# Where a unit's second scores, its products and its divisions stand in a hand-written instruction order

## The chip, the cores and the metric

The kernel runs on one core of a Trainium2 chip. A core has five engines that run at the same time, each through its own queue in order: TensorE (PE: matrix products; its weight loads are shown apart as PEld), VectorE (DVE), ScalarE (ACT), GpSimd (POOL), and SyncE (SP), which issues the transfers here. Engines wait for each other through semaphores. The metric is the device time of one launch in microseconds (us); less is better.

## The reference

One step of an encoder: 4 layers over 1024 prompt tokens and 32 decoded tokens with a past of 512, model width 1024, in float32. Each layer has one input projection that gives the mixer's columns, 4 memory query heads and a gate; then a mixer (layer 0 and 3: A, a banded attention with 12 heads and a learned bias; layer 1: B, differential attention with 6 double heads; layer 2: C, latent attention with 12 heads and a rotated key), attention over 256 memory rows, and the output projection.

```python
for i in range(DEPTH):
    h = _rmsnorm(x, norm_g[i])
    u = h @ (w_in_a, w_in_b, w_in_c)[kind][j]
    mix_u, mq, gate = u[..., :n_mix], u[..., n_mix:n_mix + MEM_W], u[..., n_mix + MEM_W:]
    br, st = _mixer_a(...) or _mixer_b(...) or _mixer_c(...)
    mo = _mem_attend(mq, mem_k[i], mem_v[i])
    y = jnp.concatenate([br, mo], axis=-1) * jax.nn.silu(gate)
    x = x + y @ w_out[i]
# every attention: p = softmax(q k^T * scale + bias or mask), o = p v
# B: p_diff = p[:, 0] - lam * p[:, 1], then an RMS norm of o
```

## The kernel before

Every float32 product is made of three products of split operands (a high and a low part of each, `PASSES`), so each weight, query, key, value and probability is split: ScalarE or VectorE writes the high part, VectorE or GpSimd subtracts it to get the low part.

A class `Plan` writes one list, `order`, and each engine's program walks through that same list and issues what it has to do for each entry. So the order of the list is the order in every engine's queue. The attention part of a layer is a stream of jobs: 2 memory jobs (M, a pair of heads each), then 6 mixer jobs. There are 12 jobs of kind A, 6 of B, 6 of C and 8 of M. A job has five units: four prompt units g0 to g3 with 256 queries each, as two tiles of 128 queries (M in the order 0, 1, 2, 3, the others 0, 2, 1, 3), and g4, the 32 decoded tokens, with one tile. In A the widths of the tiles in keys are 128 and 256 for g0, 384 and 512 for g1, 640 twice for g2 and g3; in B and C they go up to 768 (g2) and 896 and 1024 (g3); in M all are 256. What `method unit` puts in order for a unit `u` are these entries:

- `turn` (L1395, L965, L1184): TensorE transposes the probabilities of one chunk of keys into the bank `turned`, ScalarE copies them to `pt_split` and VectorE writes the remainder. The first one of a unit waits until both its tiles are divided.
- `pv` (L1425): the products of values and the turned probabilities of one chunk. It waits for the remainder.
- `S` (L1383, L1154, L956): scores of one tile of the **next** unit, `nxt`: products on TensorE, bias and row minimum on VectorE for two heads, exponentials on ScalarE. A tile wider than 512 keys uses both banks, and its products wait for the bias step of the tile before.
- `N` (L1166 to L1178): reciprocal of the sums and scaling of one tile of the next unit on VectorE, the division. For B it has another form (L1170 to L1174).
- `part` (L1362): a share of the products of a side, which is one of the projections that the next job needs. A side of M, A or B has 24 products with 352 columns. The last job of a stream has no sides beside it. After each weight's last side come a `wsplit` (ScalarE L915, GpSimd L1228) and a load, and for C a rotation `rot` (VectorE L1021 to L1024).
- `vt` (L1407, L974, L1192): turns of V; `conv` and `vconv` (L1136, L1141, GpSimd L1246, L1250): splits of the next job's operands and the cached values; `bprep`: bias of the next job; `evac` (L1208): the result of the previous unit times the gate; `bsum`, `bmul`: the norm of B.

Chunks are counted with `c`; their number is n. For A, n is 2, 4, 5, 5 and 1 for g0 to g4; for B 1, 2, 3, 4 and 1; for C 2, 4, 6, 8 and 1; for M 2 in each prompt unit and 1 for g4.

Of the kernel before, what the change touches and what calls it, by code (L numbers as in the profile page):

```python
# [194 lines left out]
class Plan:  # L195
# [158 lines left out]
            order.append(("bmul", last))  # L354

    def unit(self, u, prev, nxt, sides, jobs):

        order = self.order
        job, n = u.job, len(u.chunks)
        at = job.units.index(u)  # L360
        following = next((j for j in jobs if j.n == job.n + 1), None)
        parts = [[] for _ in range(n)]
        for i, s in enumerate(sides):
            own = list(range(n))[n * i // len(sides):n * (i + 1) // len(sides)] or [n * i // len(sides)]
            for p, c in enumerate(own):
                parts[c].append((s, p, len(own)))
        two = nxt is not None and len(nxt.tiles) == 2
        turns = [] if job is jobs[0] else list(range(len(V_TURNS[job.kind])))
        after_b = prev is not None and prev.job.kind == "B"
        if at == 4 and following is not None:  # L370
            order.append(("bprep", following))
        for c in range(n):
            self.turn(u, c)
            if c == 0:
                if prev is not None:
                    self.times_v(prev, len(prev.chunks) - 1)
                    order.append(("evac", prev))
                if nxt is not None:
                    self.scores(nxt, 0)
                if at == 0 and turns:  # L380
                    self.v_turn(job, 0)
                if at == 0 and following is not None:
                    order.append(("kload", following))
                if at == 3 and following is not None:
                    order.append(("bload", following))
                if parts[0]:
                    self.part(*parts[0][0])
                if two:
                    self.scores(nxt, 1)
                for x in parts[0][1:]:  # L390
                    self.part(*x)
                if n == 1 and nxt is not None:
                    order += [("N", nxt, t) for t in range(len(nxt.tiles))]
                if at == 1 and job is not jobs[0] and job.kind in "AB":
                    order.append(("vconv", job))
            else:
                if c == 1 and n > 2 and nxt is not None:
                    order.append(("N", nxt, 0))
                self.times_v(u, c - 1)
                if c == 2 and two:  # L400
                    order.append(("N", nxt, 1))
                if at == 3 and following is not None and c in (1, 3 if n > 4 else 2):
                    order.append(("conv", following, 0 if c == 1 else 1))
                for x in parts[c]:
                    self.part(*x)
            if after_b and c == min(1, n - 1):
                self.sum_of_squares(prev)
            if after_b and c == min(3, n - 1) and n != 2:
                order.append(("bmul", prev))
            if at == 0 and len(turns) > 1 and c == min(1, n - 1):  # L410
                self.v_turn(job, 1)
            if at == 1 and c < len(turns) - 2:
                self.v_turn(job, c + 2)
            if at == 1 and c == n - 1 and following is not None:
                order.append(("vload", following))
        if n == 2 and nxt is not None:
            order += [("N", nxt, t) for t in range(len(nxt.tiles))]
        if n == 2 and after_b:
            order.append(("bmul", prev))
        if at == 3 and following is not None and n == 2:  # L420
            order.append(("conv", following, 1))


def course():
# [1138 lines left out]
```

## Time and profile before

| | us |
|---|---|
| median of 3 runs | 3553.77 |
| lowest and highest run | 3553.51, 3557.2 |
| the profiled execution's own time | 3553.51 |
| its span | 3551.7 |
| TensorE busy | 2924.7 |
| VectorE busy | 1576.1 |
| ScalarE busy | 1221.1 |
| GpSimd busy | 832.2 |

The span is the time between the first and the last instruction of the profiled execution. Busy time is the time in which an engine has an instruction of the program at work; what is left of the span is idle. The page also gives the clock that TensorE was granted, as a share of full speed; over the whole run it was 0.884. A row of the timeline has a start and a length in us, the engine, the line, what is written and read, and in square brackets the idle time ahead of it and what ended it.

### The profile page before, as it was taken

To read this page: it belongs to the slowest core of one execution; us is meant where nothing else is said; L and a number is where in the kernel's file an instruction comes from. 1 tells how busy PE (TensorE), PEld (TensorE's weight loads), DVE (VectorE), ACT (ScalarE), POOL (GpSimd) and SP (SyncE) were. 2 spreads that over 40 slices of the span, in tenths; PEclk is the share of its full clock that TensorE was granted. 3 is DMA by queue.
4 is the path that set the end of the run, shared out by engine and by line. 5 is a ranking of instruction groups with operands and counts; after the bars stand their busy time and mean duration, and the time that the engine had idled before them with its cause. 6 is when DMAs were issued, how large, how long until landed. Compare 5 with 4: busy or idle time off the path is not lost.

```text
span 3551.7 us, 46359 instructions
## 1 busy us (share of the span) xinstructions
PE 2924.7 (82%) x18786; PEld 2708.6 (76%) x18786; DVE 1576.1 (44%) x3502; ACT 1221.1 (34%) x2680; POOL 832.2 (23%) x434
## 2 busy tenths in 40 slices
PE   5888899979888888869887667777779979999877
PEld 4787888869887777759787566666668978888777
DVE  7114555552215666661223256566551035555552
ACT  3323333332223444442232233333332233333331
POOL 7412112112412121213311222222104312122102
PEclk8998989989998999979997788788789989999979
DMA  3211111103111111103110000000013111111111
GB/s 140 91 42 47 38 38 47 38 26 122 56 36 52 43 51 43 55 20 120 60 36 31 24 10 8 6 8 6 13 64 94 44 33 47 41 52 38 47 61 61
DMA packets 55892, 167.90 MB, mean 47 GB/s; under 512 B 6464, under 2 KB 14272, under 8 KB 55168
## 3 DMA queue, kind: packets, MB, share of 16 engines
q1 hardware_dynamic: 55680, 164.94, 13.8%
q8 instruction: 149, 2.44, 0.3%
q14 instruction: 63, 0.52, 0.0%
HBM read 131.13 MB, written 33.79 MB: 46 GB/s over the span
## 4 chain that ended last, share of the span: by engine, by line
PE 68%; DVE 17%; ACT 8%; POOL 3%; issue 3%; DMA 0%; SPq 0%; DVEq 0%; ACTq 0%
PE acc L1362 32%; PE scores L1383 9%; PE acc L1425 9%; PE acc L1341 8%; PE turned L1395 5%; ACT prob L956 3%; DVE prob L1154 3%; DVE prob L1177 2%; PE scores L1294 2%; POOL h_split L1236 2%; DVE pt_split L1184 2%; DVE raw L1042 2%; DVE prob L1178 1%; ACT pt_split L965 1%; DVE prob L1172 1%
## 5 line engine op out<-in xcount | busy, mean ns | idle before, releaser
L1362 PE MATMUL acc<-h_split,w_hi 128*128 128x352 f32 (+3 forms) x5116 | 1280.8, 334 | 70.2 <-POOL w_lo L1228 40.1
L1362 PEld LDWEIGHTS acc<-h_split,w_hi 128*128 128x128 f32 x5116 | 915.0, 198 | 91.4 <-POOL w_lo L1228 43.5
L1228 POOL TENSOR_TENSOR w_lo<-w_raw,w_hi 128x1024 fp32r<-128x1024 f32 (+2 forms) x172 | 389.9, 2270 | 2013.0 <-ACT w_hi L915 2012.9
L1362 PE MATMUL acc<-h_split,w_lo 128*128 128x352 f32 (+3 forms) x2558 | 840.9, 329 | 0.0
L956 ACT ACTIVATE prob<-prob,stat 128x256 f32<-128x256 f32 (+9 forms) x576 | 386.7, 672 | 608.4 <-DVE stat L1154 608.4
L1425 PE MATMUL acc<-pt_split,v_split 128*64 128x256 f32 (+4 forms) x3486 | 515.4, 290 | 70.7 <-DVE pt_split L1184 64.7
L1395 PE MATMUL turned<-ident,prob 128*128 128x128 f32 (+2 forms) x1866 | 311.0, 294 | 298.6 <-DVE prob L1178 218.1
L1184 DVE TENSOR_TENSOR pt_split<-turned,pt_split 128x512 fp32r<-128x512 f32 (+4 forms) x564 | 303.0, 552 | 488.1 <-ACT pt_split L965 487.0
L1154 DVE CUSTOM_DVE_ANT_0 prob<-scores,bias 128x256 f32<-128x256 f32 (+9 forms) x576 | 343.3, 634 | 388.8 <-PE scores L1383 385.2
L1362 PEld LDWEIGHTS acc<-h_split,w_lo 128*128 128x128 f32 x2558 | 503.9, 197 | 0.0
L1395 PEld LDWEIGHTS turned<-ident,prob 128*128 128x128 f32 (+2 forms) x1866 | 229.0, 152 | 351.6 <-DVE prob L1178 235.7
L1425 PEld LDWEIGHTS acc<-pt_split,v_split 128*64 128x64 f32 (+1 forms) x3486 | 417.2, 168 | 95.4 <-DVE pt_split L1184 84.7
L965 ACT ACTIVATE pt_split<-turned 128x512 fp32r<-128x512 f32 (+4 forms) x564 | 260.9, 481 | 469.7 <-PE turned L1395 468.1
L1383 PE MATMUL scores<-k_split,q_split 64*128 64x512 f32 (+10 forms) x2196 | 355.0, 392 | 62.1 <-DVE stat L1154 31.6
L1383 PEld LDWEIGHTS scores<-k_split,q_split 64*128 64x128 f32 (+3 forms) x2196 | 232.3, 216 | 134.3 <-issue 61.1
L1341 PE MATMUL acc<-h_split,w_hi 128*128 128x352 f32 x1152 | 280.2, 327 | 9.2 <-POOL w_lo L1228 9.2
L915 ACT ACTIVATE w_hi<-w_raw 128x1024 fp32r<-128x1024 f32 (+2 forms) x172 | 166.5, 972 | 297.9 <-PE acc L1341 219.9
L1341 PEld LDWEIGHTS acc<-h_split,w_hi 128*128 128x128 f32 x1152 | 203.4, 192 | 10.2 <-issue 10.2
L1136 DVE CAST q_split<-q_raw 128x256 fp32r<-128x256 f32 (+1 forms) x52 | 28.1, 540 | 386.2 <-ACT q_raw L875 386.2
L1341 PE MATMUL acc<-h_split,w_lo 128*128 128x352 f32 x576 | 187.3, 325 | 0.0
L1294 PE MATMUL scores<-h_split,w_hi 128*128 128x352 f32 x512 | 133.8, 346 | 52.4 <-POOL h_split L1236 39.8
L1099 DVE TENSOR_TENSOR y_sb<-acc,y_sb 128x352 f32<-128x352 f32 x72 | 37.8, 525 | 253.5 <-PE acc L1341 253.5
(102 smaller groups left out, 2844.6 us busy)
## 6 DMA issues: line engine op xcount, KB each, us to landing
w_raw<-w SPq DMA_DIRECT2D x148, 512.0 KB, 3.5
x_scr<-y_sb SPq DMA_DIRECT2D x24, 528.0 KB, 5.3
y_sb<-x_scr SPq DMA_DIRECT2D x24, 528.0 KB, 5.4
bias<-rel_in SPq DMA_DIRECT2D x24, 320.0 KB, 4.2
raw<-kcache SPq DMA_DIRECT2D x18, 256.0 KB, 3.7
v_cache<-vcache SPq DMA_DIRECT2D x18, 256.0 KB, 3.7
y_sb<-x_in SPq DMA_DIRECT2D x8, 528.0 KB, 5.8
y_out<-raw SPq DMA_DIRECT2D x8, 528.0 KB, 2.7
```

What stands on the lines that cost most here:

```text
L915: act.activation(w_hi[:, n % 2, 0:wide], w_raw[:, n % 2, 0:wide], ACT.Copy).then_inc(whi_made.mark(n), 1)
L956: act.activation(p, p, ACT.Exp, scale=-1.0, bias=stat[0:tile.rows, i:i + 1], accum_out=stat[0:tile.rows, 8 + i:9 + i]).then_inc(exps_ready ...
L965: ins = act.activation(pt[0:rows, chunk.p % 2, 0, c0:c0 + n], t_ps[chunk.a % 2][0:rows, c0:c0 + n], ACT.Copy)
L1154: dve.tensor_tensor_reduce(out=prob[0:tile.rows, at:at + tile.width], in0=s_ps[lane][0:tile.rows, tile.at:tile.at + tile.width], in1=bias[ ...
L1184: ins = dve.tensor_tensor(pt[0:rows, chunk.p % 2, 1, c0:c0 + n], t_ps[chunk.a % 2][0:rows, c0:c0 + n], pt[0:rows, chunk.p % 2, 0, c0:c0 + ...
L1228: pool.tensor_tensor(w_lo[:, n % 2, 0:wide], w_raw[:, n % 2, 0:wide], w_hi[:, n % 2, 0:wide].bitcast(F32), ALU.subtract).then_inc(wlo_made ...
L1294: ins = pe.matmul(pair_banks[3 * i + c][:, 0:n], (w_hi, w_lo)[ws][:, w % 2, 128 * k:128 * k + 128], x[:, xs, k, a:a + n], start=k == 0 and ...
L1341: ins = pe.matmul(acc[i % 2][:, 0:n], (w_hi, w_lo)[ws][:, w % 2, 128 * k:128 * k + 128], h_v[:, xs, k, a:a + n], start=k == 0 and y == 0, ...
L1362: ins = pe.matmul(acc[s.bank][:, 0:s.cols], (w_hi, w_lo)[ws][:, w, 128 * k:128 * k + 128], x(xs, k), start=k == 0 and y == 0, stop=k == s. ...
L1383: ins = pe.matmul(s_ps[lane][0:tile.rows, tile.at + col:tile.at + col + n], q[rows, qs, tile.q0:tile.q0 + tile.rows], k[rows, ks, key:key ...
L1395: ins = pe.transpose(t_ps[chunk.a % 2][0:n, to:to + rows], prob[0:rows, at:at + n], ident[0:rows, 0:rows])
L1425: ins = pe.matmul(acc[0][0:width, dst:dst + w], v_sp[0:n, vs, block, 64 * lane:64 * lane + width], pt[0:n, chunk.p % 2, ps, src:src + w], ...
```

## The change

In `unit`, the entries of a unit stand in another order. The second tile's scores of the next unit move from chunk 0 to chunk 2 (to the last chunk if a unit has 2 or 3 chunks, and to right behind the first tile's scores if it has 1). The product `pv` of the chunk before moves behind the side's parts. The division of the second tile moves to the unit's end, that of the first to chunk 2, or to the end as well where there are fewer than 4 chunks. The conversions of the next job's operands come in chunks 1 and 2. The first turn of V comes ahead of the first scores, and `bmul` of B comes in chunk 1 or 0.

```diff
+        second = 2 if n >= 4 else min(1, n - 1)
...
-            if c == 0:
-                if prev is not None:
-                    self.times_v(prev, len(prev.chunks) - 1)
-                    order.append(("evac", prev))
-                if nxt is not None:
-                    self.scores(nxt, 0)
-                if at == 0 and turns:
+            if c == 0 and prev is not None:
+                self.times_v(prev, len(prev.chunks) - 1)
+                order.append(("evac", prev))
+            if at == 0 and c == 0:
+                if turns:
                     self.v_turn(job, 0)
-                if at == 0 and following is not None:
+                if following is not None:
                     order.append(("kload", following))
-                if at == 3 and following is not None:
+            if c == 0 and nxt is not None:
+                self.scores(nxt, 0)
+            if at == 3 and following is not None:
+                if c == 0:
                     order.append(("bload", following))
-                if parts[0]:
-                    self.part(*parts[0][0])
-                if two:
+                else:
+                    if c <= 2:
+                        order.append(("conv", following, c - 1))
+            if two and c == second:
+                if second >= 2:
+                    order.append(("N", nxt, 0))
+                if n == 1:
                     self.scores(nxt, 1)
-                for x in parts[0][1:]:
-                    self.part(*x)
-                if n == 1 and nxt is not None:
-                    order += [("N", nxt, t) for t in range(len(nxt.tiles))]
-                if at == 1 and job is not jobs[0] and job.kind in "AB":
-                    order.append(("vconv", job))
-            else:
-                if c == 1 and n > 2 and nxt is not None:
-                    order.append(("N", nxt, 0))
+            for x in parts[c]:
+                self.part(*x)
+            if two and c == second and n > 1:
+                self.scores(nxt, 1)
+            if after_b and c == 0:
+                self.sum_of_squares(prev)
+            if c > 0:
                 self.times_v(u, c - 1)
-                if c == 2 and two:
-                    order.append(("N", nxt, 1))
...
+        if two:
+            if second < 2:
+                order.append(("N", nxt, 0))
+            order.append(("N", nxt, 1))
```

TensorE at the end of an A job's g4, where the next unit is the next job's g0 (scores 128x128 and 128x256 are its two tiles). Before, the last rows ahead of g0's transposes:

```order
L1362 MATMUL acc<-h_split,w_hi 128x352 x2
L1362 MATMUL acc<-h_split,w_lo 128x352
L1383 MATMUL scores<-k_split,q_split 128x256 x6
L1395 MATMUL turned<-ident,prob 128x128 x4
L1425 MATMUL acc<-pt_split,v_split 64x32 x30
```

After, the same place begins with both score groups, and the side's products follow (two rows of them stand here):

```order
L1424 MATMUL acc<-pt_split,v_split 64x128 x12
L1382 MATMUL scores<-k_split,q_split 128x128 x6
L1382 MATMUL scores<-k_split,q_split 128x256 x6
L1361 MATMUL acc<-h_split,w_hi 128x352 x2
L1361 MATMUL acc<-h_split,w_lo 128x352
```

The second tile's scores have moved from behind the side to ahead of it. Line numbers after are one less than before.

VectorE in an A job from g0 to g2, where 128x128 x2 of `pt_split` is the last chunk of g0 and 128x640 is the second tile of g2. Before:

```order
L1154 ISA prob,stat<-scores,bias 128x640
L1154 ISA stat 128x1
L1184 TENSOR_TENSOR pt_split<-turned,pt_split 128x128 x2
L1192 TENSOR_TENSOR v_split<-turned,v_split 128x512
L1166 RECIPROCAL stat<-stat 128x2
L1177 TENSOR_SCALAR prob<-prob,stat 128x640
```

After:

```order
L1183 TENSOR_TENSOR pt_split<-turned,pt_split 128x128 x2
L1153 ISA prob,stat<-scores,bias 128x640
L1153 ISA stat 128x1
L1153 ISA prob,stat<-scores,bias 128x640
L1153 ISA stat 128x1
L1191 TENSOR_TENSOR v_split<-turned,v_split 128x512
L1165 RECIPROCAL stat<-stat 128x2
L1176 TENSOR_SCALAR prob<-prob,stat 128x640
```

The bias step of the second tile has moved behind the chunk's remainder; the V turn stays between it and the divisions.

VectorE in a C job at the end of g2, where `w_rest` with `rope_sb` is the rotation, and 128x512 the second tile of g1. Before, the rotation is followed by g1's first chunk:

```order
L1021 TENSOR_TENSOR raw_60<-w_rest,rope_sb 32x1056
L1022 TENSOR_TENSOR w_rest<-w_rest,rope_sb 32x2x528
L1024 TENSOR_TENSOR w_rest<-w_rest,raw_60 32x2x528
L1184 TENSOR_TENSOR pt_split<-turned,pt_split 128x512
L1208 TENSOR_TENSOR y_sb<-acc,y_sb 64x256 x2
```

After:

```order
L1020 TENSOR_TENSOR raw_60<-w_rest,rope_sb 32x1056
L1021 TENSOR_TENSOR w_rest<-w_rest,rope_sb 32x2x528
L1023 TENSOR_TENSOR w_rest<-w_rest,raw_60 32x2x528
L1165 RECIPROCAL stat<-stat 128x2
L1176 TENSOR_SCALAR prob<-prob,stat 128x512
L1177 TENSOR_SCALAR prob<-prob,stat 128x512
L1183 TENSOR_TENSOR pt_split<-turned,pt_split 128x512
```

The second division of g1 has moved from chunk 2 to behind the rotation.

## Rows read from the trace of the kernel before

**Rows 1.** The page: the span, and busy time by engine.
```profile
span 3551.7 us, 46359 instructions
PE 2924.7 (82%) x18786; PEld 2708.6 (76%) x18786; DVE 1576.1 (44%) x3502; ACT 1221.1 (34%) x2680; POOL 832.2 (23%) x434
```
**Rows 2.** Waits: engine, tile and line, awaited: us, times, longest.
```profile
PE turned L1395 <- DVE prob L1178: 218.1, 64, 7.5
...
PE turned L1395 <- DVE prob L1174: 74.6, 24, 6.5
```
**Rows 3.** Timeline (start, us, engine, ...), an A job's g4 to the next g0.
```profile
571.47 0.55 PE L1383 MATMUL scores<-k_split,q_split 64*128 64x128 f32 x6
...
575.97 0.62 PE L1383 MATMUL scores<-k_split,q_split 64*128 64x256 f32 x6
...
577.52 2.46 DVE L1177 TENSOR_SCALAR prob<-prob,stat 128x128 f32<-128x128 f32 x1
...
577.56 2.34 POOL L1228 TENSOR_TENSOR w_lo<-w_raw,w_hi 128x1024 fp32r<-128x1024 f32 x1 [4.62 <-ACT w_hi L915]
...
580.96 0.90 PE L1395 MATMUL turned<-ident,prob 128*128 128x128 f32 x3 [4.37 <-DVE prob L1178]
```
**Rows 4.** Timeline of an A job from g0 to g2.
```profile
512.03 1.25 PE L1383 MATMUL scores<-k_split,q_split 64*128 64x512 f32 x12
...
515.02 0.81 ACT L956 ACTIVATE prob<-prob,stat 128x640 f32<-128x640 f32 x1
...
518.00 0.60 PE L1407 MATMUL turned<-ident,raw 128*128 128x128 f32 x4
...
521.66 0.55 DVE L1178 TENSOR_SCALAR prob<-prob,stat 128x640 f32<-128x640 f32 x1
...
522.26 1.11 PE L1395 MATMUL turned<-ident,prob 128*128 128x128 f32 x4 [3.66 <-DVE prob L1178]
```
**Rows 5.** Windows (busy us, then granted clock PEclk, DMA) and timeline.
```profile
580.96:590.20 9.24, 9.24 (x57) 8.76 (x58) 2.64 (x7) 2.36 (x6) 0.00 (x0) 0.50 0.23 83
...
585.24 2.18 PE L1383 MATMUL scores<-k_split,q_split 64*128 64x512 f32 x12
...
593.07 1.25 PE L1383 MATMUL scores<-k_split,q_split 64*128 64x512 f32 x12
```
**Rows 6.** Timeline of memory jobs: g0 to g1, and a weight split.
```profile
248.70 0.69 PE L1383 MATMUL scores<-k_split,q_split 64*128 64x256 f32 x6
...
250.42 0.49 ACT L956 ACTIVATE prob<-prob,stat 128x256 f32<-128x256 f32 x1
...
253.72 0.66 PE L1395 MATMUL turned<-ident,prob 128*128 128x128 f32 x4 [1.10 <-DVE prob L1178]
...
306.16 2.40 POOL L1228 TENSOR_TENSOR w_lo<-w_raw,w_hi 128x1024 fp32r<-128x1024 f32 x1 [24.02 <-ACT w_hi L915]
```
**Rows 7.** Timeline of a B job: g0 to g2, and g1 to g3.
```profile
1310.17 0.16 DVE L1166 RECIPROCAL stat<-stat 128x2 f32<-128x2 f32 x1
...
1312.85 1.02 DVE L1174 SCALAR_TENSOR_TENSOR prob<-prob,stat 128x768 f32<-128x768 f32 x1
...
1313.92 0.66 PE L1395 MATMUL turned<-ident,prob 128*128 128x128 f32 x4 [0.88 <-DVE prob L1174]
...
1348.08 1.11 PE L1395 MATMUL turned<-ident,prob 128*128 128x128 f32 x4 [5.58 <-DVE prob L1174]
```
**Rows 8.** Timeline of a C job: g0 to g2, rotation, g3.
```profile
2291.21 1.12 PE L1395 MATMUL turned<-ident,prob 128*128 128x128 f32 x4 [7.49 <-DVE prob L1178]
...
2310.16 1.25 DVE L1021 TENSOR_TENSOR raw<-w_rest,rope_sb 32x1056 f32<-32x1056 f32 x1 [1.00 <-ACT w_rest L875]
...
2313.17 1.25 DVE L1024 TENSOR_TENSOR w_rest<-w_rest,raw 32x1056 f32<-32x1056 f32 x1
...
2318.09 0.80 PE L1383 MATMUL scores<-k_split,q_split 96*128 96x512 f32 x1 [4.03 <-DVE stat L1154]
...
2346.26 0.47 PE L1425 MATMUL acc<-pt_split,v_split 128*64 128x256 f32 x1 [4.29 <-DVE pt_split L1184]
```

More of the change, by code:

```diff
@@ L388, in unit @@
-                if two:
-                    self.scores(nxt, 1)
-                for x in parts[0][1:]:
-                    self.part(*x)
-                if n == 1 and nxt is not None:
-                    order += [("N", nxt, t) for t in range(len(nxt.tiles))]
-                if at == 1 and job is not jobs[0] and job.kind in "AB":
-                    order.append(("vconv", job))
-            else:
-                if c == 1 and n > 2 and nxt is not None:
-                    order.append(("N", nxt, 0))
-                self.times_v(u, c - 1)
-                if c == 2 and two:
-                    order.append(("N", nxt, 1))
[L402 to L405, printed above, removed]
+                else:
+                    if c <= 2:
+                        order.append(("conv", following, c - 1))
@@ L406, in unit @@
+            if two and c == second:
+                if second >= 2:
+                    order.append(("N", nxt, 0))
+                if n == 1:
+                    self.scores(nxt, 1)
+            for x in parts[c]:
[5 more added lines that the diff above has]
+            if c > 0:
+                self.times_v(u, c - 1)
             if after_b and c == min(1, n - 1):
-                self.sum_of_squares(prev)
@@ L408, in unit @@
-            if after_b and c == min(3, n - 1) and n != 2:
                 order.append(("bmul", prev))
@@ L413, in unit @@
                 self.v_turn(job, c + 2)
+            if at == 1 and c == 0 and job is not jobs[0] and job.kind in "AB":
+                order.append(("vconv", job))
             if at == 1 and c == n - 1 and following is not None:
                 order.append(("vload", following))
[L416 to L419, printed above, removed]
+            if nxt is not None and not two and c == min(1, n - 1):
+                order.append(("N", nxt, 0))
         if at == 3 and following is not None and n == 2:
             order.append(("conv", following, 1))
+        if two:
+            if second < 2:
+                order.append(("N", nxt, 0))
+            order.append(("N", nxt, 1))
 def course():
```

## The prediction

> **What bounds the kernel now.** I read the page first, then who waited for whom, then the timeline of one job of each kind. TensorE is busy for 2924.7 of 3551.7 us [rows 1]; its queue is one stream of sides, scores, transposes and products, so the time is its work plus its waits. In the stream of units its largest waits stand ahead of the transposes of probabilities: 218.1 us for the division of jobs A, C and memory, 74.6 us for that of B [rows 2]. The timeline shows them at the first transpose of a unit, which needs both tiles of that unit divided. Three things feed such a wait: how early the second tile's scores stand on TensorE, what VectorE and ScalarE have queued before the division, and whether GpSimd is at work just then.
>
> That last one is seen after a decoded unit. Scores of the second tile start at 575.97; VectorE's first scaling, 128 columns, starts at 577.52 and takes 2.46 us, ending at 579.98; GpSimd's weight remainder runs from 577.56 to 579.90. The transposes then start at 580.96 after 4.37 us of idle [rows 3]. So about 2.2 us of it is a scaling that stands still while GpSimd works. The Trainium skill's page SBUF — State Buffer, section Who interferes with whom, has the rule: VectorE in a two-port mode and GpSimd lock each other out of a shared port, and whoever issues first keeps it. The trace agrees in these two rows.
>
> The other cost of a wait is TensorE's clock. From 580.96 to 590.20, right behind that wait, the granted clock is 0.50; a group of twelve 512- and 128-column score products takes 2.18 us at 585.24 and 1.25 us at 593.07, when the clock is back at its upper level, 2.4 GHz [rows 5].
>
> **The change, part by part.** No arithmetic is added or removed. Four things move: the second tile's scores, the product of each chunk relative to the sides' parts, the division (mostly to the unit's end), and the small steps (V turns, conversions, rotation, bmul). I price the wait ahead of each unit by unit kind, taking one job of a kind and multiplying.
>
> *A jobs, 12.* After the decoded unit (one chunk) both score groups now precede the 24 products of the side, which last from about 572 to 576 [rows 3]. The same chain then ends before the side does, and before the weight remainder begins: the wait of 4.37 us goes. With it goes the half clock behind it: 9.24 us at 0.50 would be at most 4.6 us; not all of this is bound by the array, so I take 3.3. What is late next there is the side itself, which is work.
> From g0 (two chunks) to g2 the scores now stand behind the second side instead of ahead of it. Counted from their start X, in the durations of before: the second exponential starts at X+3.0 and ends near X+3.8, as 515.02 against 512.03. Only then does ScalarE copy the V turn, VectorE take its remainder and divide both tiles; today that takes from the V turn's end at 518.60 to 522.26, 3.66 us, of which four scalings of 0.55 with their reciprocals, overlapping a little, are 2.3 and copy and remainder 1.3. So the transposes start at X+7.4. TensorE has work only for scores, one product and the V turn, to X+2.4. Wait 5.0 instead of 3.66 [rows 4]: +1.35, and +1.0 of clock. In g2, g1 and g3 short waits of the products for pt_split go (a long one, of a C job, is in rows 8), since a product now has a side's part ahead of it, but the second division stands behind the last chunk's copy and adds 0.5 to 1.0 twice: net -0.2.
> Sum for A: -4.4 -3.3 +1.35 +1.0 -0.2 = -5.5, times 12 = -66.
>
> *B jobs, 6.* The decoded unit gives the same: -3.9 and -2.4 of clock. But g0 has one chunk, and its divisions now stand behind bmul and the second V turn. Before they ran from about 1310.2 to 1313.8 while the side went on, wait 0.88. Now they start 1.3 us after the turn (copy and remainder, as worked out for A) and last 3.7, so the wait is about 5.1: +4.2, and +1.8 of clock. The second 512-wide-plus tile needs both banks, so with nothing between, it waits for the bias of the first, +1.6. From g1 to g3 the wait stays near the present 5.58 (no collision, but the scores stand later): +0.4 [rows 7]. Rest +0.1. Sum +1.8, times 6 = +11.
>
> *C jobs, 6.* VectorE's rotation of a query is three operations, from 2310.16 to 2314.42, 4.3 us. Before, it held up the next unit's bias, and the scores of g3's second tile waited 4.03. Now it stands ahead of two things: of the second tile's bias in g0 (wait 7.49 becomes about 9, +1.5) and of the second division at the end of g2, where TensorE has one product, 0.8 us, as cover against 4.3 + 1.1: a new wait of 5. Against it go the 4.03 and, estimated at half of that, the wait of a product behind it. The scores of g3's second tile, 1024 columns, and their division at the end of g1 add about 3.3 (the wait of B for the same width, 5.58 in rows 7, less the work of the last chunk), and the clock the rest: +4.5. Both conversions now follow in two neighbouring chunks of g3 instead of with a chunk between; before the first cost 4.29 [rows 8], now the second shows too: +2.5. Decoded unit: -0.9. Sum +7.6, times 5, and +2 for the last job, which has no sides: +40.
>
> *Memory jobs, 8.* All four prompt units have two chunks. From the scores' start to the transposes the chain is 5.0 us with a pt_split copy and remainder between (248.70 to 253.72). These now stand earlier, so exponentials end at X+2.2 (250.91), the second division 0.8 later (for 640 columns it was 1.1, half of A's 2.3), and the transposes start at X+3.1; TensorE has scores and one product, to X+1.4. Wait 1.7. In the three second memory jobs that carry the mixer's sides there was no wait ahead of these units: 9 places. In the first jobs, 12 places, it was 1.10 [rows 6]. At the transition g2 to g3 a weight split is queued just before: GpSimd's remainder takes 2.40 us and would start at X+1.6, just in front of the scalings: wait 3.75 there, in 7 places. So 6 x 1.7 + 3 x 3.75 + 8 x 0.6 + 4 x 2.65 = 37, and 7 x 1.7 of clock = 12: +49.
> By the skill's rule above (the first to issue keeps the port) the scaling could win those seven races instead and GpSimd wait. By that the sum would be 7 x 2.05 + 12 = 26 us lower.
>
> **The sum.** -66 + 11 + 40 + 49 = +34. The profiled execution took 3553.51 us, span 3551.7, and the median of the runs is 3553.77, the same. So 3553.5 + 34 = 3587.5; I say 3588.
> Bounds of what the trace doesn't show: the clock's gain in A and B between 0 and 4.6 a job (+54 to -29 against what I took); the clock's price of new waits between 0 and 3.4 for each of some 31 places (-45 to +45); the collision in the memory jobs none or seven (-14 to 0 without its clock); the chunk waits of C, 4.0 and 4.3 here, kept or all gone (+20 to -50). These don't fall together; I take the half of each.
>
> **The rivals.**
> 1. *Faster: C's queue clears.* If pulling scores and division apart frees VectorE in the wide units, the 4.03 and the 4.29 go and the rotation hides: -8.3, +1.5 in g0 and +0.8 for what is late elsewhere. Then C is -6 a job and not +7.6. It decides when the work between rotation and next unit reaches 5 us; I count 0.8. For it: TensorE waited in C oftener than anywhere, at single places up to 7.49 [rows 8]. Against: the operations and their sum on VectorE stay. Time 3553.5 - 66 + 11 - 36 + 49 = 3512.
> 2. *Slower still: the clock.* The half clock behind the decoded unit stays, since the transposes and small products there are short, and every new wait brings a stretch at half clock. Then A and B lose 12 x 3.3 + 6 x 2.4 = 54 us of gain, less what VectorE catches up on while TensorE is slow, for which I take 14: 3553.5 + 34 + 40 = 3628. For it: 0.50 follows a wait in rows 5. Against: the side before the transposes is then unbroken.
> 3. *No change:* the new waits are half of my count because tile one's division runs under tile two's exponentials. Then +34 shrinks by half of 11 + 40 + 49, to -16, and with A's clock gain halved, 20, to +4: 3558.
> 4. *The port race* of the paragraph above, won by VectorE: 3588 - 26 = 3562.
>
> **How the numbers follow.** My forecast has 0.55, its own range 3562 to 3615. Rival 1 has 0.17, rival 2 0.13, rival 3 0.08, rival 4 0.07. For 8 in 10 I go from 3530 to 3634. About 0.2%, 7 us, is what can be told from no change here. Faster: rival 1, a part of rival 3 and the tail of the forecast, 0.22. Same: 0.10. Slower: 0.68.
>
> **What would show it.** In the profile after: the wait of A behind the decoded unit is gone and the 128-column scaling takes 0.3 us; the wait ahead of g2 in A is 5 and behind four V turns; B's g0 shows 5 where 0.88 was; second memory jobs show waits of 1.7 at each unit; in C a wait of about 5 ends with a division right behind a rotation. TensorE's waits for the divisions rise from 218.1 + 74.6 to 330 or more, those for pt_split and stat fall, and its busy time hardly moves but for the clock. If A's wait remains, or the memory jobs run without waits, the sum is wrong; if the mean clock rises clearly, rival 1's direction is right.

## The result, and the profile after

The changed kernel took 3669.2 us (median of 4 runs, 3658.3 to 3675.0) against 3555.5 us before (median of 4, 3553.5 to 3560.5): a ratio of 1.0315, with a 95% interval of 1.0287 to 1.0341. It is slower, as forecast, but by about 114 us and not by 34, and it lies above the range that was given. One of the four runs of e5 below took 6573.3 us at a granted clock of 0.46, against 3580.5 to 3580.8 for the other three, and is left out of its figures. The page of the changed kernel, its span, its busy time by engine and the granted clock in 40 slices (tenths of full speed):

```profile
span 3667.6 us, 46359 instructions
PE 2939.5 (80%) x18786; PEld 2713.4 (74%) x18786; DVE 1550.0 (42%) x3502; ACT 1227.0 (33%) x2680; POOL 837.0 (23%) x434
PEclk8998999989989888878997977878779998999989
```

Against [rows 1] the instruction count is the same and TensorE's busy time is 15 us longer, the span 116 us. So about 101 of the 116 us are time in which TensorE stood, and 15 are work that took longer. The waits (engine, line, awaited line: us in total, times, longest) say for what:

```profile
PE turned L1394 <- DVE prob L1177: 286.5, 95, 8.2
PE turned L1394 <- DVE prob L1173: 117.7, 24, 7.5
DVE y_sb L1214 <- ACT b_rstd L988: 65.5, 12, 8.9
PE acc L1424 <- DVE pt_split L1183: 49.1, 28, 4.8
```

Lines are one lower than before. L1177 and L1173 are the L1178 and L1174 of [rows 2]: 218.1 became 286.5 (+68), and 74.6, which is B's alone, became 117.7 (+43). The third row is the one to stop at: VectorE itself stands 65.5 us in 12 places in front of `bmul` (L1214), in B only. The waits for the divisions come to 404 us together, where the prediction had 330 or more; those of products for pt_split fell as it said, from 64.7 us before to 49.1.

To see where it went I took each unit's time, from its first transposes to the first transposes of the next unit, from both timelines (so a wait ahead of a unit lies in the time of the unit before it), and added the differences by kind of job (the transition from a memory job into the next layer is counted with the jobs of that layer, as in the prediction):

| jobs | forecast, us | measured, us |
|---|---|---|
| A, 12 | -66 | -57 |
| B, 6 | +11 | +86 |
| C, 6 | +40 | +38 |
| memory, 8 | +49 | +51 |
| all else | 0 | -2 |
| sum | +34 | +116 |

Three of the four sums hold. B is off by 75 of the 82 us that are missing, and A by 9. B's 86 hold 2 us behind its last unit. To compare B unit by unit, each term of the forecast goes to the unit in whose time it lies: the wait ahead of g0 to g4, the clock behind it to g0, the wait ahead of g2 to g0, the clock behind that to g2.

| unit of B | forecast, us | measured, us |
|---|---|---|
| g4, -3.9 a job | -23 | +3 |
| g0, -2.4 + 4.2 + 1.6 | +20 | +46 |
| g2, +1.8 | +11 | +24 |
| g1 and g3, +0.4 + 0.1 | +3 | +13.5 |

This is the timeline of the changed kernel at a decoded unit of B, the place that answers to the A transition of [rows 3] (start, duration, engine, line, what; in brackets the idle time before and what ended it). The side's last products are on TensorE until about 1318:

```profile
1317.90 0.59 PE L1434 MATMUL turned<-b_squares,ones 128*128 128x256 f32 x2
1318.46 1.05 ACT L914 ACTIVATE w_hi<-w_raw 128x1024 fp32r<-128x1024 f32 x1
1319.41 0.47 ACT L985 ACTIVATE b_rstd<-turned,small 128x256 f32<-128x256 f32 x1
1319.59 2.34 POOL L1227 TENSOR_TENSOR w_lo<-w_raw,w_hi 128x1024 fp32r<-128x1024 f32 x1 [4.58 <-ACT w_hi L914]
1319.90 0.42 ACT L988 ACTIVATE b_rstd<-b_rstd 128x256 f32<-128x256 f32 x1
1320.42 1.79 DVE L1214 TENSOR_TENSOR y_sb<-y_sb,b_rstd 128x256 f32<-128x256 f32 x1 [5.12 <-ACT b_rstd L988]
1322.13 0.15 DVE L1165 RECIPROCAL stat<-stat 128x2 f32<-128x2 f32 x1
...
1323.73 0.48 DVE L1173 SCALAR_TENSOR_TENSOR prob<-prob,stat 128x256 f32<-128x256 f32 x1
...
1324.28 0.90 PE L1394 MATMUL turned<-ident,prob 128*128 128x128 f32 x3 [5.78 <-DVE prob L1173]
```

Read it from below. The transposes waited 5.78 us for the last scaling. The divisions took only 2.1 us, from 1322.13, and their exponentials had ended at 1316.3, before the side did. They stood behind `bmul`. That waited for b_rstd, which ScalarE could make only after the product of the sum of squares (1317.90) and after the weight's high half; and the product stood on TensorE behind the side. `bmul` itself then took 1.79 us beside GpSimd's remainder. So the early scores gained their time, and VectorE's queue threw it away. In the kernel before, the divisions were ahead of the sum of squares and of `bmul` in one-chunk units; the diff shows it, and I had priced A's decoded unit and carried it over to B.

The same kernel holds a control. The first B job comes behind a memory job, so no `bmul` stands in that decoded unit. There the wait ahead of g0 fell from 4.95 us to 0.52:

```profile
1138.26 0.55 PE L1394 MATMUL turned<-ident,prob 128*128 128x128 f32 x3 [0.52 <-DVE prob L1173]
```

In each of the five places with a B job ahead it is 5.78.

### The profile page after: what moved, and what is told of

The parts are those of the page before. It is cut to its first block, busy times and chain, and to the rows that moved or that the text cites. A ratio compares the mean times of both kernels' runs of the same rounds, so it can differ in the third digit from the quotient of the medians.

```text
span 3667.6 us, 46359 instructions
## 1 busy us (share of the span) xinstructions
PE 2939.5 (80%) x18786; PEld 2713.4 (74%) x18786; DVE 1550.0 (42%) x3502; ACT 1227.0 (33%) x2680; POOL 837.0 (23%) x434
## 4 chain that ended last, share of the span: by engine, by line
PE 65%; DVE 17%; ACT 10%; issue 3%; POOL 3%; DMA 1%; SPq 0%; DVEq 0%; ACTq 0%
PE acc L1361 32%; PE scores L1382 8%; PE acc L1340 8%; PE acc L1424 7%; PE turned L1394 5%; ACT prob L955 5%; DVE prob L1176 3%; DVE prob L1153 3%; PE scores L1293 2%; POOL h_split L1235 2%; DVE pt_split L1183 2%; DVE prob L1177 2%; DVE raw L1041 2%; ACT pt_split L964 1%; POOL w_lo L1227 1%
## 5 line engine op out<-in xcount | busy, mean ns | idle before, releaser
L1361 PE MATMUL acc<-h_split,w_hi 128*128 128x352 f32 (+3 forms) x5116 | 1308.8, 339 | 98.8 <-POOL w_lo L1227 42.4
L1394 PE MATMUL turned<-ident,prob 128*128 128x128 f32 (+2 forms) x1866 | 318.2, 299 | 414.2 <-DVE prob L1177 286.5
L1424 PE MATMUL acc<-pt_split,v_split 128*64 128x256 f32 (+4 forms) x3486 | 496.6, 286 | 50.1 <-DVE pt_split L1183 49.1
L1176 DVE TENSOR_SCALAR prob<-prob,stat 128x256 f32<-128x256 f32 (+9 forms) x234 | 144.5, 617 | 8.3
```

What stands on the lines that cost most here:

```text
L1176: dve.tensor_scalar(p[0], p[0], inverse[0], None, ALU.mult)
L1361: ins = pe.matmul(acc[s.bank][:, 0:s.cols], (w_hi, w_lo)[ws][:, w, 128 * k:128 * k + 128], x(xs, k), start=k == 0 and y == 0, stop=k == s. ...
L1394: ins = pe.transpose(t_ps[chunk.a % 2][0:n, to:to + rows], prob[0:rows, at:at + n], ident[0:rows, 0:rows])
L1424: ins = pe.matmul(acc[0][0:width, dst:dst + w], v_sp[0:n, vs, block, 64 * lane:64 * lane + width], pt[0:n, chunk.p % 2, ps, src:src + w], ...
```

## The experiments

Each is a change of order alone. The kernel before was run beside each group and took 3560.7, 3561.9 and 3555.7 us (medians of 7); kernels are compared by their ratio to it. Line numbers shift by a few.

### e1: bmul behind the divisions in one-chunk units

```diff
--- the changed kernel
-            if after_b and c == min(1, n - 1):
+            if after_b and c == 1:
                 order.append(("bmul", prev))
...
             order.append(("N", nxt, 1))
+        if after_b and n == 1:
+            order.append(("bmul", prev))
```

> The changed kernel, but in units of one chunk (decoded units, and g0 of B) the multiplication bmul of the unit before stands behind the two divisions, as it did before the change, and not ahead of them. Theory (the divisions of B wait for the root-mean-square of the unit before, which waits for a product that is queued behind the side on TensorE): B's decoded units lose their wait of about 5.8 us ahead of g0 like those of A, some 5 us in each of 6, and g0 gains about 1 to 2 us in each: together -30 to -40, so 3630 to 3640, and TensorE's waits for L1173 fall from 117.7 by some 30. Rival (the clock and the GpSimd remainder hold B's wait, the multiplication only fills it): within 7 us of 3669.

Measured 3628.2 us, ratio 1.0194 (1.0179 to 1.0209): 41 us less than the changed kernel. Its timeline at the same decoded unit:

```profile
1308.68 0.48 DVE L1175 SCALAR_TENSOR_TENSOR prob<-prob,stat 128x256 f32<-128x256 f32 x1
...
1309.53 0.59 PE L1436 MATMUL turned<-b_squares,ones 128*128 128x256 f32 x2
1309.96 0.49 PE L1396 MATMUL turned<-ident,prob 128*128 128x128 f32 x3
```

The last scaling ends 0.8 us before the transposes start, which have no bracket: no wait. The total wait for B's division falls from 117.7 to 87.0. By unit times the decoded units give back 32 (2 of them behind the last unit) and g0 11. The theory holds and the rival (the clock holds it) falls. In g0 not all comes back: the wait ahead of g2 stays 5.20, and the second scores wait 2.80 us for their bank in place of 1.79.

### e2: the sum of squares late again

```diff
--- the changed kernel
-            if after_b and c == 0:
-                self.sum_of_squares(prev)
             if c > 0:
                 self.times_v(u, c - 1)
+            if after_b and c == min(1, n - 1):
+                self.sum_of_squares(prev)
```

> The changed kernel, but the sum of squares of the B unit before (a product into the bank of the transposes, then logarithm and exponential) stands behind the first chunk's product in the second chunk, as before the change, and not behind the sides' part of chunk 0. It differs in B units of two or more chunks only. Theory (in B the early sum of squares keeps the bank while ScalarE is still at a weight's high half, so the second chunk's transposes wait, 1.3 us in each g2): -1.3 to -2.5 in each of 5 g2, some less in g1 and g3, together -5 to -15, so about 3659. Rival (the division at the end of g2 and g1 is what costs the 20 us there, not the sum of squares): within 5 us of 3669, with the wait ahead of g1 unchanged at 2.4.

Measured 3689.5 us, ratio 1.0364 (1.0348 to 1.0379): 17 to 20 us more. Both expectations missed, the sign too. In two-chunk units `bmul` still stands ahead of the divisions, now right behind its own cause. The rows, in g1 of B:

```profile
1395.08 0.42 DVE L1214 TENSOR_TENSOR y_sb<-y_sb,b_rstd 128x256 f32<-128x256 f32 x1 [2.18 <-ACT b_rstd L988]
1395.42 0.16 DVE L1165 RECIPROCAL stat<-stat 128x2 f32<-128x2 f32 x1
...
1399.96 0.90 PE L1394 MATMUL turned<-ident,prob 128*128 128x128 f32 x3 [8.14 <-DVE prob L1173]
```

The wait of 6.3 us ahead of g3 in the changed kernel is 8.1 here. With `bmul` behind the divisions as well (e3) it is 5.5, so this is the mechanism of e1 in a second place, and the early sum of squares, which I had suspected, was a help as long as `bmul` came early. In g2 the late sum of squares only shifts a wait: the changed kernel waits 1.32 us for b_rstd ahead of g2's second transposes and 2.37 ahead of g1, e2 and e3 wait not at all and 3.70.

### e3: both, with bmul behind the divisions everywhere in B

```diff
--- e2
-            if after_b and c == min(1, n - 1):
-                order.append(("bmul", prev))
...
             order.append(("N", nxt, 1))
+        if after_b:
+            order.append(("bmul", prev))
```

> The changed kernel with both: the sum of squares as before the change, and bmul behind the divisions in all units of B. Theory: the two gains add, as they lie in different units: 3669 - 35 - 10 = about 3624, and what is left of B's loss (some 40 us of 88) is g0's late divisions, which this kernel keeps. Rival (only the place of the divisions in g2, g1, g0 counts): 3660 or more.

Measured 3625.8 us, ratio 1.0184 (1.0167 to 1.0201): as e1 within the intervals. So in units of two and more chunks the places of `bmul` and of the sum of squares together cost 2 to 3 us at most, and most of the 38 us of g2, g1 and g3 has another cause. e6 narrows it down.

### e9: one-chunk divisions right behind the sides' parts

```diff
--- the changed kernel
                 self.part(*x)
...
+            if two and n == 1:
+                order += [("N", nxt, 0), ("N", nxt, 1)]
             if after_b and c == 0:
                 self.sum_of_squares(prev)
...
-        if two:
+        if two and n > 1:
```

> The changed kernel, but in units of one chunk with two tiles to come the two divisions stand right behind the sides' parts, ahead of the sum of squares, of bmul and of the second V turn. It holds what e1 does and in addition brings B's g0 its divisions early; the scores of both tiles stay ahead of both parts. Theory (of B's g0, 17.6 us before and 25.8 in the changed kernel, 2.8 is the early scores, as e7 showed against e4, 1.7 is bmul, as e1 showed, and the rest the divisions behind the V turn): g0 comes to 17.9, which is 6.2 x 5 + 4 = 35 less than e1: 3593. Rival (the V turn's copy and remainder then wait in their turn and hold the unit behind): 3615 or more.

Measured 3591.0 us, ratio 1.0105 (1.0087 to 1.0123), to forecast 3593. Against e1, g0 of B falls from 24.2 to 19.1 us in one job, 4.7 in the mean of six. In the changed kernel g0's divisions ran from 1347.25 and the wait ahead of g2 was 5.20:

```profile
1351.00 1.11 PE L1394 MATMUL turned<-ident,prob 128*128 128x128 f32 x4 [5.20 <-DVE prob L1173]
```

Here the same pair and the transposes are

```profile
1308.15 0.21 DVE L1171 TENSOR_SCALAR stat<-stat,small 128x1 f32<-128x1 f32 x1
...
1310.63 1.02 DVE L1175 SCALAR_TENSOR_TENSOR prob<-prob,stat 128x768 f32<-128x768 f32 x1
...
1316.26 0.63 PE L1396 MATMUL turned<-ident,prob 128*128 128x128 f32 x4 [0.21 <-ACT b_rstd L987]
```

The divisions end 4.6 us before the transposes, at 1311.7. Only B units differ from the changed kernel, so where the divisions stand in VectorE's queue in one-chunk units of B alone is worth 75 us by the ratios (1.0315 - 1.0105), set against the 114 that the changed kernel lost. Some of these 75 had been forecast: the wait of 5.1 us ahead of g2 and its clock.

### e5 and e6: the old order by number of chunks

```diff
--- the changed kernel
         for c in range(n):
+            if n == 2:        # e6: if n >= 3
+                ...           the loop body of the kernel before
+            else:
...
```

> The changed kernel, but units of two chunks (all prompt units of the memory jobs, g0 of A and C, g1 of B) are ordered as before the change: second scores between the two parts of chunk 0, the chunk's product ahead of the second chunk's parts. Theory (the terms of the sum for these units are real and add): memory jobs give back 52 (18 + 37 by the units' times, less 3), A's g0 2.0 x 12 = 24, B's g1 12 and C's g0 10: 98 us, so about 3571. Rival (the loss follows the mean clock and not these units, so undoing a third of the places gives a third of what the kernel lost): 3669 - 40 = 3630.

> The changed kernel, but units of three and more chunks (g1, g2, g3 of A, g2 and g3 of B, g1, g2, g3 of C) are ordered as before the change. Theory: by the units' times C gives back 35, B's g2 and g3 26, A's wide units 21: 82 us, so about 3587; in C the wait behind the rotation at the end of g2 goes and the 4.03 us of the scores in g3 come back. Rival (C's waits only change their places, and its gain is under 10): 3615 or more.

e5 measured 3580.8 us, ratio 1.0057 (1.0037 to 1.0078): 88 us less than the changed kernel. e6 measured 3585.1, ratio 1.0069 (1.0049 to 1.0090): 84 less. The theory gave 98 and 82. Both rivals, 3630 and 3615, are out: the loss is in the units and does not follow the mean clock. By unit times e5 gives back 50 in the memory jobs, 23 in A's g0 and g2, 10 in C's g0, but 3 in B's g1, where I had put 12; e6 gives back 39 in C's wide units, 17 in A's, and 23 in B's g2 and g1. So some 23 of the 38 us in B's wider units come with the new order of g2 and g3. e6 puts that order back whole, so it does not show which of its moves it is. The waits point at the divisions at the unit's end: ahead of g1 the changed kernel waits 2.37 us for the last scaling, e6 0.54, with nothing but a product ahead of the transposes as cover.

### e4 and e7: the early scores by themselves

```diff
--- the kernel before
+                if two and at == 4:       # e7: n == 1
+                    self.scores(nxt, 1)
                 if parts[0]:
                     self.part(*parts[0][0])
-                if two:
+                if two and at != 4:       # e7: n > 1
                     self.scores(nxt, 1)
```

> The kernel before with one piece of the change: in decoded units the second tile's scores stand ahead of the side and not behind its first part; the divisions keep their place right behind the side, ahead of the sum of squares and bmul. Theory (the gain of the change is there, and B would have it too without the new order of bmul): A's 12 transitions, 3 of the memory jobs and 1 to 2 of C give -57 to -65, B's 6 give -25 to -38: about 3553 - 95 = 3460. Rival (the gain is borrowed: what starts earlier in the decoded unit waits in g0 instead): 3553 - 30 or less gain, 3525 or above.

> As e4, but in all units of one chunk, so in g0 of B too: both score groups stand ahead of both parts of the sides; the divisions stay right behind the parts. Against e4 it differs in 6 units. Theory (the second scores are wider than 512 columns and need both banks, so with nothing between they wait for the bias of the first, 1.6 us, which nothing gives back since the wait ahead of g2 was only 0.9): 1.6 - 0.5 = +1.1 in each of 6, so 3407 + 7 = 3414. Rival (scores earlier are better everywhere in one-chunk units): 3400 or less. Second rival (most of the +8 us that the change costs in this g0 comes from the scores and not from the late divisions): 3440 or more.

e4 measured 3407.6 us, ratio 0.9572 (0.9558 to 0.9586): 153 us faster than the kernel before, where I had expected about 95. I had not counted the clock of the units behind in full. By unit times g4 of A gives -47 and g0 behind it -40; of B -23 and -14; the transitions out of memory jobs, -14, and C, -11, all but complete it. For A that is -4.7 and -3.4 a job, where the prediction had -4.4 and -3.3; for B -4.3 and -2.4, where it had -3.9 and -2.4. The gain of the change was priced rightly for both. e7 measured 3424.2, ratio 0.9618 (0.9602 to 0.9634): 16 us more than e4, where I expected 7; it lies between the theory's 3414 and the second rival's 3440. B's g0 grows by 2.8 us in the five jobs that have sides. Its second scores in e7, with the wait for the first bias:

```profile
1241.05 2.29 PE L1385 MATMUL scores<-k_split,q_split 64*128 64x512 f32 x12 [0.74 <-DVE stat L1156]
```

And the window behind the transposes (us, busy time and count of PE, PEld, DVE, ACT, POOL, then the granted clock, the share of DMA and GB/s), in e7 and then in e4:

```profile
1235.18:1245.00 9.82, 9.08 (x53) 7.75 (x54) 6.37 (x12) 4.95 (x12) 2.36 (x1) 0.65 0.37 138
```

```profile
1230.28:1240.00 9.72, 9.72 (x74) 8.97 (x75) 5.30 (x10) 4.78 (x12) 2.37 (x1) 1.00 0.41 139
```

A wait of 0.74 us and a granted clock of 0.65 in place of 1.00: the bank wait was worth less than the 1.6 us predicted, the clock more. This pair is of one place. Over the six g0 of B the same windows have 0.62 to 1.00 in e7, five of them under 0.7, and 0.67 to 1.00 in e4, one of them under 0.8.

### e8: the weight split behind the scores

```diff
--- the kernel before, decoded units
                 self.part(*parts[0][0])    # its wsplit and wload held back
                 self.scores(nxt, 1)
+                order += split
                 order += [("N", nxt, t) for t in range(len(nxt.tiles))]
```

> The kernel before, where only the weight split behind the side of a decoded unit (ScalarE's high half, GpSimd's remainder, and the next load) is put behind the second tile's scores; the scores stay behind the side. Theory (half of the 4.37 us ahead of A's g0 is a scaling that stands still beside the remainder, 2.2 us, and some is the high half ahead of the exponential, 1.0 us): the wait falls to about 1.2, the 128-column scaling takes 0.3, and with some clock behind it 12 + 6 + 3 places give 21 x 3.2 to 21 x 5 = 67 to 105: about 3553 - 80 = 3473. Rival (the lateness of the scores makes the wait, and the remainder then falls on the next scaling or on the copies instead): less than 25 us of gain, 3530 or more.

Measured 3523.9 us, ratio 0.9899 (0.9883 to 0.9914): 38 us less, under the theory's 67 and over the rival's 25. The scaling is free and the wait halved:

```profile
490.07 0.29 DVE L1182 TENSOR_SCALAR prob<-prob,stat 128x128 f32<-128x128 f32 x1
...
491.65 0.66 PE L1400 MATMUL turned<-ident,prob 128*128 128x128 f32 x4 [2.51 <-DVE prob L1183]
...
491.77 2.36 POOL L1233 TENSOR_TENSOR w_lo<-w_raw,w_hi 128x1024 fp32r<-128x1024 f32 x1 [6.30 <-ACT w_hi L920]
```

The window behind it, with the columns as above:

```profile
491.65:500.50 8.85, 8.85 (x71) 8.41 (x72) 3.33 (x8) 2.86 (x7) 2.36 (x1) 0.81 0.26 91
```

Against [rows 3]: 2.46 us became 0.29, the wait 4.37 became 2.51. I had expected 1.2, taking the high half's 1.0 off as well; but the exponential then waited for VectorE's bias instead, and starts 1.1 us after the scores in place of 1.4. And the half clock of [rows 5] went only in part: 0.81 in this stretch, the scores of twelve still at 2.07 us in it. Over the twelve places it is 0.50 to 0.81 behind the same wait, where before had 0.50 to 0.65. A's g0 took 20.6 us in the mean of the ten jobs with sides, against 21.5 before and 18.0 in e4.

### e12: the split in the memory jobs

```diff
--- the changed kernel, memory jobs, second chunk of two
             for x in parts[c]:
                 self.part(*x)              # its wsplit and wload held back
...
             order.append(("N", nxt, 1))
+        order += late
```

> The changed kernel, but in the two-chunk units of the memory jobs a weight split (high half, remainder, next load) that falls into the second chunk stands behind both divisions at the unit's end, and not ahead of the second tile's scores. Theory (in the 7 transitions g2 to g3 the wait of 3.7 is 1.7 and the GpSimd remainder beside the scalings): it falls by about 2 in 7 places, 14, and by up to 1 more of clock: 3669 - 16 = 3653. Rival (the high half on ScalarE is then late for the next side, whose products wait for the remainder): 3669 or more.

Measured 3649.8 us, ratio 1.0270 (1.0252 to 1.0287), 16 us less by the ratios. The changed kernel at the transition g2 to g3, and then e12:

```profile
271.74 2.53 DVE L1176 TENSOR_SCALAR prob<-prob,stat 128x256 f32<-128x256 f32 x1
271.78 2.35 POOL L1227 TENSOR_TENSOR w_lo<-w_raw,w_hi 128x1024 fp32r<-128x1024 f32 x1 [33.06 <-ACT w_hi L914]
...
275.32 0.65 PE L1394 MATMUL turned<-ident,prob 128*128 128x128 f32 x4 [3.67 <-DVE prob L1177]
```

```profile
271.58 0.35 DVE L1180 TENSOR_SCALAR prob<-prob,stat 128x256 f32<-128x256 f32 x1
...
273.15 0.66 PE L1398 MATMUL turned<-ident,prob 128*128 128x128 f32 x4 [1.67 <-DVE prob L1181]
```

3.67 and 1.67: the forecast's 3.75 with and 1.7 without the remainder, both seen.

### e10 and e11: two steps on from e4

```diff
--- e4
+            if n == 2 and at == 0 and c == 1 and nxt is not None:
+                order += [("N", nxt, t) for t in range(len(nxt.tiles))]
             if at == 0 and len(turns) > 1 and c == min(1, n - 1):
                 self.v_turn(job, 1)
...
-        if n == 2 and nxt is not None:
+        if n == 2 and at != 0 and nxt is not None:
             order += [("N", nxt, t) for t in range(len(nxt.tiles))]
# e11, also: a ("rot", ...) that falls into the last chunk is appended behind the divisions
```

> As e4, and in g0 of A and C (two chunks, with a second V turn) the two divisions stand ahead of that V turn on VectorE, not behind it. The 3.66 us ahead of g2 in A ended a chain of V copy, remainder and four scalings. Theory (the divisions have had their exponentials since the first chunk and can run under the side): the wait ahead of A's g2 falls under 0.7, with about 1 us of clock, in 12 units: -45; C's g2 wait of 6.95 falls by some 1.5 in 6: -9; 3407 - 54 = 3353. Rival (TensorE then waits for the V turn's bank or the remainder, and the wait moves by one instruction): above 3390.

> As e10, and a rotation that falls into the last chunk of a unit stands behind that unit's divisions. Theory (in C's g0 the rotation of 4.3 us stands on VectorE ahead of the divisions that g2's transposes wait for, and nobody needs the rotated query so soon): the wait ahead of g2 in C, 6.95 before, falls to about 2 to 3, 5 to 6 places, some clock with it: 3353 - 24 = about 3330, 20 to 30 under e10. Rival (the copy of the next side needs the buffer that the rotation reads, and TensorE waits for that): within 7 us of e10.

e10 measured 3355.1 us, ratio 0.9438 (0.9423 to 0.9453); e11 3336.3, ratio 0.9382 (0.9363 to 0.9401), to forecasts of 3353 and about 3330. The wait ahead of A's g2, 3.66 in [rows 4], is 0.42 in e10:

```profile
482.80 0.66 PE L1399 MATMUL turned<-ident,prob 128*128 128x128 f32 x4 [0.42 <-DVE prob L1182]
```

In C, which I had thought would gain 1.5 already in e10, it fell only from 7.49 [rows 8] to 6.89, since the rotation was still ahead of the divisions:

```profile
2165.79 1.25 DVE L1028 TENSOR_TENSOR q_even_raw<-q_even_raw,raw 32x1056 f32<-32x1056 f32 x1
2167.07 0.17 DVE L1170 RECIPROCAL stat<-stat 128x2 f32<-128x2 f32 x1
...
2169.60 1.11 PE L1399 MATMUL turned<-ident,prob 128*128 128x128 f32 x4 [6.89 <-DVE prob L1182]
```

and with the rotation last (e11) it starts after the transposes do:

```profile
2154.80 0.66 PE L1405 MATMUL turned<-ident,prob 128*128 128x128 f32 x4 [1.64 <-DVE prob L1188]
...
2155.38 1.25 DVE L1031 TENSOR_TENSOR raw<-q_even_raw,rope_sb 32x1056 f32<-32x1056 f32 x1
```

e11 is 219 us under the kernel before and 333 under the changed one, with one move of the change, the early scores in decoded units, and two that it does not make: divisions ahead of the second V turn, and the rotation behind the divisions.

## Why the prediction was wrong, step by step

- **What bounds the kernel** was right: TensorE's busy time grew by 15 us, the span by 116, so it was waits that moved.
- **A, -66 against -57.** Right in its large parts. Behind the decoded unit the wait is gone (g4 11.05 to 6.39 us) and the window 503.16 to 512.00 has clock 1.00; ahead of g2 I forecast 5.0 us and the trace has 4.87. The small waits in wider units, which I netted to -0.2, came to about +0.6 a job. In the changed kernel, the transposes of g0 (no bracket, no wait) and of g2:

```profile
503.16 0.60 PE L1394 MATMUL turned<-ident,prob 128*128 128x128 f32 x4
...
523.39 0.90 PE L1394 MATMUL turned<-ident,prob 128*128 128x128 f32 x3 [4.87 <-DVE prob L1177]
```

- **B, the decoded unit: the step that failed.** "The decoded unit gives the same: -3.9 and -2.4 of clock." The early scores do give that (e4: -4.3 and -2.5). But the same edit put `bmul` ahead of the divisions, and I counted moved `bmul` only in g0. It costs the wait back, 5.78 against 4.32 us before, and the clock: the window 1324.28 to 1333.00 has 0.50. That is 26 us in g4's time, and the 14 us of clock that g0's time did not gain. e1 takes this piece away by itself: -41 us with g0's share.
- **B's g0** was right in its wait (5.1 forecast, 5.20) and nearly in the scores' wait for both banks (1.6, and 1.79 in the trace). Its three terms add up to +7.6 a job, and its unit time grew by 7.6, but that is chance: 1.8 of the terms is clock that lies in g2's time, and the measured time lacks the decoded unit's 2.4 of clock. By unit time the forecast was +3.4. `bmul`, which I had put among the causes of the wait, is none: the wait is 5.20 in e1 too, where it stands behind. 4.7 of the 7.6 us were the place of the divisions (e9 against e1). What is left between +3.4 and +7.6, beyond the clock not gained, is 1.8 a job: 0.6 is a wait ahead of the side's second part, the rest stays open.
- **B's wide units: the second step that was mis-sized.** "The wait stays near the present 5.58 ... +0.4", "rest +0.1". Measured: g2 +24, of which 11 had been forecast as clock, g1 +11, g3 +3 over all jobs. I had priced a division behind the last chunk at 0.5 to 1.0 in A and in C's g2 at a wait, and gave B's g2, with three chunks and wider scalings, no wait. In the trace TensorE waits 3.7 us in such a g2, where it was 0.8: 1.32 for b_rstd and 2.37 for the last scaling. Ahead of g3 it waits 6.3 and not 5.58. e6 gives 23 us of the 38 back; the rest stays open.
- **C, +40 against +38.** The main mechanism was right: the rotation stands ahead of the last division at the end of g2, and the transposes of g1 wait 5.17 us for my 5 (timeline of the changed kernel). The 4.03 of the scores in g3 is gone, as forecast, and the new wait ahead of g3 is 3.54 for my 3.3. Two other terms missed and cancelled. The second conversion was to add 2.5 in g3, but the two waits there went from 1.66 and 4.29 to 3.79 and 1.72. And the side's products in g1 wait 2.72 us for `w_rest`, where it was 0.16, which no term had. So the agreement of the sum is in part luck.

```profile
2410.60 1.25 DVE L1023 TENSOR_TENSOR w_rest<-w_rest,raw 32x1056 f32<-32x1056 f32 x1
2411.88 0.17 DVE L1165 RECIPROCAL stat<-stat 128x2 f32<-128x2 f32 x1
...
2412.48 0.48 DVE L1177 TENSOR_SCALAR prob<-prob,stat 128x512 f32<-128x512 f32 x1
...
2413.02 0.69 PE L1394 MATMUL turned<-ident,prob 128*128 128x128 f32 x2 [5.17 <-DVE prob L1177]
```

- **Memory, +49 against +51.** Right: e5 gives 50 back, and the two waits, 1.67 and 3.67, are as forecast to 0.1 us (e12).
- **The sum** was off by B's 75 us and 7 more, chiefly A's; with B as it was the same working gives +109.
- **The rivals.** None of the four names what happened. 1 (C clears) is refuted by C's +38. 2 (the clock) had the direction, and the half clock did stay behind B's decoded unit, but there it came with the wait; behind A's, where rival 2 had most of its loss, it is 1.00. 3 (the new waits are half) is refuted by 4.87, 5.20 and 1.67 us. 4 (VectorE wins the port) is refuted by the 2.53 us above.

On rival 4: the Trainium skill's page SBUF — State Buffer, section Who interferes with whom, lets the first to issue keep the shared port. I wrote that the trace agrees in [rows 3]; it does so on the lockout, and not on who keeps the port. In these records VectorE's scaling starts at 271.74 and GpSimd at 271.78, and it is VectorE that stands, here and in [rows 3] (577.52 and 577.56). So an order of starts in the trace, 0.04 us apart, did not tell who held the port; the measurement decides. The section also says that a VectorE instruction with two inputs in SBUF contends with GpSimd's reads. The trace agrees: `bmul` (y_sb and b_rstd) took 1.79 us beside the remainder, and 0.42 alone (e2, at 1395.08).

## What to carry to other kernels

When an edit moves a step in an in-order queue, list for each of its kinds of places what now stands ahead of the instruction that the bounding engine waits for, and follow each of those to its own cause: a multiplication that takes 0.4 us alone went with 5.8 us of wait, because its input came from behind four microseconds of products and a weight's high half. Price each kind of unit from its own order, not from the nearest one that looks alike. And take a change with several moves apart before judging it: here one of them was worth 153 us by itself, and the others hid it.

## What was not expected of the hardware

- The clock's answer to a shorter wait is not in proportion. Ahead of A's g0 a wait of 4.37 us goes with a granted clock of 0.50 to 0.65 in the 9 us behind it, 2.51 with 0.50 to 0.81 (e8), none with 1.00 in all twelve places (e4); the unit behind takes 21.5, 20.6 and 18.0 us. Most of the 3.5 us came only with the last part of the wait. Ahead of g2 the step from 3.66 to 0.42 brought 3.2 us of wait and 2.3 us in the unit behind it (e10).
- The same rows do not always get the same clock. In e8 the wait is 2.51 us in all twelve places, and the clock behind it is 0.81 in five and 0.50 to 0.62 in seven. In the place of e7 shown above the clock had fallen before the wait of 0.74: the stretch 1235.18 to 1237.34 has 1.00, and 1237.34 to 1240.31, with the first scores and the V turn and no wait in it, 0.56. What lowered it there was not tried.
